# Hybrid encoder step: the sample rows of the even output projection taken out of the third sweep and into the first, in plain fp32; sample scores in three parts; the last output tile in two halves

### What is the reference?

```python
# even layer (ya, yb: 1024 columns each)
o = einsum('ble,ed->bld', concatenate([ya, yb], axis=-1), w_out)   # 2048 x 1024
x = x + rmsnorm(o, g_post)
# odd layer, for each of 8 heads; sample queries see 256 cached keys and 32 new ones
s = einsum('blhd,bshd->bhls', q, k_all) * scale + (f_q - f_k)
p = softmax(where(key_pos <= q_pos, s, -inf))
out = einsum('bhls,bshd->blhd', p, v_all)
y = x + rmsnorm(einsum('ble,ed->bld', silu(z) * out, w_out), g_post)
```

### Which lines change?

The sample rows no longer take part in the third sweep, which has two tiles a unit instead of three. In the first sweep each unit gets four fp32 matmuls (`out_sample`) for them, on the raw weights: 32 stationary columns, 256 moving columns, each into its own 32 partitions of bank 4. The reload of a raw slot waits for these as well. ScalarE copies the result to SBUF at unit 15. The sample rows' norm, residual and pre-norm are put between the units 39 to 45 of the third sweep. The sample scores of heads 0 to 6 are computed in three matmuls of 96 keys, each into its own 32 partitions of one bank, instead of one of 288. The last tile of the final output takes its mean ahead of its gain, and is combined and stored in two halves.

```diff
@@ sync: raw weight slots
             if idx >= W_OE + 2 and idx < W_F:
                 sp.wait_ge(S("oe_lo"), idx - 1 - W_OE)
+            if idx >= W_OE + 2 and idx < W_OE + 18:
+                sp.wait_ge(S("smp_mm"), idx - 1 - W_OE)
...
-            if u == 45:
-                sp.wait_ge(S("oe_lo"), 40)
+            if u == 39:
+                sp.wait_ge(S("oe_lo"), 34)
                 x_again(SMP)
@@ tensor
+    PART = D // 4
+    def sample_part(q):
+        return PB[4][q * DEC:(q + 1) * DEC, 0:PART]
+    PART3 = (PAST + DEC) // 3
+    def sample_scores(k):
+        return PB[3][k * DEC:(k + 1) * DEC, 0:PART3]
...
-                if t != SMP:
-                    mm(out, ysl[:, own], wh[:, cols], start=False, stop=False)
+                mm(out, ysl[:, own], wh[:, cols], start=False, stop=False)
...
+        def out_sample(u):
+            k = u % 16
+            pe.wait_ge(S(f"w_raw{u % 2}"), loads_of_slot(tile_no(W_OE + u, 1, 0)))
+            y = YB[:, k, SEQ:TOK] if k < 8 else YA[:, k - 8, SEQ:TOK]
+            raw = WRAW[:, (W_OE + u) % 2, :, :].rearrange("p k c -> p (k c)")
+            for q in range(4):
+                last = mm(sample_part(q), y, raw[:, q * PART:(q + 1) * PART], start=k == 0, stop=k == 15)
+            last.then_inc(S("smp_mm"), 1)
...
-            tiles = range(3 * sweep, 3 * sweep + 3)
+            tiles = range(3 * sweep, min(3 * sweep + 3, NB))
...
                 units_ready(u)
+                if 0 < u < 16:
+                    out_sample(u)
...
-        for j, t in ((2, SMP), (0, 6), (1, 7)):
+        for j, t in ((0, 6), (1, 7)):
...
+            if b == NB and not masked:
+                for k in range(3):
+                    cols = slice(SEQ + k * PART3, SEQ + (k + 1) * PART3)
+                    mm(sample_scores(k), q, KALL[:, cols], stop=k < 2)
+                mm(sample_scores(2)[:, PART3 - DEC:PART3], IDENTB[0:rows, 0:rows], MASKD[0:rows, 0:rows],
+                   start=False).then_inc(S("sc_mm"), 1)
+                return
@@ scalar
-            return copy(high[:, 0:2 * P + DEC], src[:, 6 * P:TOK])
+            return copy(high[:, 0:2 * P], src[:, 6 * P:SEQ])
...
+            if u == 15:
+                act.wait_ge(S("smp_mm"), 16)
+                copy(SMPS[:, :], PB[4][:, 0:PART]).then_inc(S("smp_out"), 1)
...
+                if u == 39:
+                    squares(SMP)
+                if u == 40:
+                    squares_sample()
+                if u == 41:
+                    root(SMP)
+                if u == 44:
+                    squares_x1(SMP)
+                    root_x1(SMP)
...
-        squares(SMP)
-        squares_sample()
         squares(6)
-        root(SMP)
         root(6)
         squares(7)
         split_high(tile_no(W_QKVZ, 1, 0))
-        squares_x1(SMP)
         squares_x1(6)
-        root_x1(SMP)
@@ vector
+                if u == 39:
+                    gained(SMP)
+                if u == 40:
+                    mean(SMP)
+                if u == 43:
+                    residual(SMP)
+                if u == 44:
+                    mean_x1(SMP)
+                if u == 45:
+                    normed_x1(SMP)
-        gained(SMP)
         gained(6)
-        mean(SMP)
         mean(6)
-        residual(SMP)
         gained(7)
         mean(7)
         residual(6)
-        mean_x1(SMP)
-        normed_x1(SMP)
...
-        for h in range(6, 18):
+        for h in range(6, 17):
             out_gained(h)
             if h % 2 == 1:
                 out_mean(h // 2)
                 out_rows(h // 2)
+        out_mean(8)
+        out_gained(17)
+        out_rows(8, parts=2)
```

More of the change, by code:

```diff
@@ L253, in hybrid_trunk @@
     YSL3 = at("YSLD", ys_at + 3 * P * 4, [P, 3 * P], f32r)
+    SMPS = at("SMPS", ys_at + 6 * P * 4, [P, D // 4])
     r = Region(A_R5, A_W)
@@ L612, in _ @@
             dst = y_sample[0] if b == SMP else y_prompt[0][b * P:(b + 1) * P, :]
-            sp.wait_ge(S("y_done"), n + 1)
-            sp.dma_start(dst, X1T[n % 2][0:rows, :]).then_inc(S(f"y_stored{n % 2}"), 16)
+            parts = 2 if n == len(FINAL) - 1 else 1
+            for c in range(parts):
+                cols = slice(c * (D // parts), (c + 1) * (D // parts))
+                sp.wait_ge(S("y_done"), n + 1 + c)
+                sp.dma_start(dst[:, cols], X1T[n % 2][0:rows, cols]).then_inc(S(f"y_stored{n % 2}"), 16)
             if n + 2 < len(FINAL):
@@ L621, in _ @@
         for name, n in (("ssd_stored", 16), ("conv_stored", 6), ("gv_stored", 1), ("lf_stored", 2),
-                        ("k_stored", 16), ("v_stored", 16), ("y_stored0", 5), ("y_stored1", 4)):
+                        ("k_stored", 16), ("v_stored", 16), ("y_stored0", 6), ("y_stored1", 4)):
             sp.wait_ge(S(name), 16 * n)
@@ L1091, in _ @@
                             pe.wait_ge(S("s_read"), 24)
+                        if t == 3:
+                            pe.wait_ge(S("smp_out"), 1)
                         if t >= 4:
@@ L1096, in _ @@
                             pe.wait_ge(S("h1_lo"), 6)
-                    out_step(t, u, j).then_inc(S("p_chunk"), 1)
+                    out_step(t, u, j).then_inc(S("p_chunk"), 2 if t == NB - 1 else 1)
+                if u == 0:
+                    out_sample(u)
         units_ready(46)
         units_ready(47)
-        for j, t in ((2, SMP), (0, 6), (1, 7)):
+        for j, t in ((0, 6), (1, 7)):
             out_step(t, 46, j)
-            out_step(t, 47, j).then_inc(S("p_chunk"), 2)
+            out_step(t, 47, j).then_inc(S("p_chunk"), 3)
         w_f = tile_no(W_F, 1, 0)
@@ L1656, in squares @@
             for c in range(2):
-                act.wait_ge(S("p_chunk"), 3 * (W_OE + 16 * (t // 3) + 15) + t % 3 + 1 if t < 6 else 3 * (W_OE + 46) + 2 * (place(t) - 5))
-                bank = PB[PAIRS[t % 4][c]]
                 if t == SMP:
-                    copy(OGT[2][0:DEC, c * HALF:(c + 1) * HALF], bank[DEC:2 * DEC, :]).then_inc(S("o_sq"), 1)
-                else:
+                    act.wait_ge(S("oe_lo"), 33)
+                    copy(OGT[2][0:DEC, c * PART:(c + 1) * PART], SMPS[c * DEC:(c + 1) * DEC, :]).then_inc(S("o_sq"), 1)
+                else:
+                    act.wait_ge(S("p_chunk"), 3 * (W_OE + 16 * (t // 3) + 15) + t % 3 + 1 if t < 6
+                                else 3 * (W_OE + 46) + 3 * (t - 5))
+                    bank = PB[PAIRS[t % 4][c]]
                     wait(act, "o_sq", 2 * place(t) + c)
                     if t == 6:
-                        act.wait_ge(S("s_sq"), 1)
+                        act.wait_ge(S("x1_sq"), 7)
                     act.activation(JUNK[:, c * HALF:(c + 1) * HALF], bank[:, :], ACT.Square,
@@ L1669, in squares_sample @@
             act.wait_ge(S("o_g"), 14)
-            act.wait_ge(S("x1_sq"), 6)
+            act.wait_ge(S("x1_sq"), 5)
+            act.wait_ge(S("o_sq"), 12)
             act.activation(JUNK[0:DEC, :], OGT[2][0:DEC, :], ACT.Square, accum_out=OSA[0:DEC, SMP:SMP + 1]) \
@@ L1683, in squares_x1 @@
             wait(act, "x1_sq", place(t))
-            act.wait_ge(S("o_sq"), 6 * (t // 3) + 4 + 2 * (t % 3 == 2) if t < 6 else 18)
+            if t == 5:
+                act.wait_ge(S("s_sq"), 1)
+            act.wait_ge(S("o_sq"), 6 * (t // 3) + 4 + 2 * (t % 3 == 2) if t < 6 else 14 if t == SMP else 18)
             act.activation(JUNK[0:rows, :], src[0:rows, :], ACT.Square, accum_out=OSX[0:rows, t:t + 1]) \
@@ L2259, in lows @@
             else:
-                tt(YSL[u % 3][:, 0:2 * P], src[:, 6 * P:SEQ], high[:, 0:2 * P].bitcast(f32), ALU.subtract)
-                last = tt(high[:, 2 * P + DEC:2 * P + 2 * DEC], src[:, SEQ:TOK], high[:, 2 * P:2 * P + DEC].bitcast(f32),
-                          ALU.subtract)
+                last = tt(YSL[u % 3][:, 0:2 * P], src[:, 6 * P:SEQ], high[:, 0:2 * P].bitcast(f32), ALU.subtract)
             if u >= 2:
@@ L2279, in gained @@
                 bank = PB[PAIRS[t % 4][c]]
-                dve.wait_ge(S("o_sq"), 2 * place(t) + c + 1)
+                dve.wait_ge(S("o_sq"), 2 * place(t) + (2 if t == SMP else c + 1))
                 if t == SMP:
-                    tt(og[0:DEC, cols], bank[0:DEC, :], og[0:DEC, cols], ALU.add).then_inc(S("o_g"), 1)
+                    q = 2 + c
+                    dve.tensor_copy(og[0:DEC, q * PART:(q + 1) * PART], SMPS[q * DEC:(q + 1) * DEC, :]).then_inc(S("o_g"), 1)
                 else:
@@ L2463, in turn_steps @@
                     key0, width = (SEQ, PAST + DEC) if i == NB else (0, (i + 1) * P)
-                    own = width if not project else width - rows
-                    n = (own + 511) // 512
+                    parts = project and i == NB
+                    own = width - rows if project and not parts else width
+                    step = PART3 if parts else 512
+                    n = (own + step - 1) // step
                     diagonal = SB[0:rows, own:width]
-                    if project:
+                    if own == width:
```

(28 more changed lines are left out.)

### What does the profiler show before the change?

How to read it: one execution, slowest core, us unless ns; L and a number is a source line. 1 busy time by engine, 2 the same in 40 slices (tenths; PEclk the granted TensorE clock), 3 DMA queues, 4 the chain that set the end, 5 groups by cost and what they waited for, 6 DMA issues and landing times.

```text
span 1557.1 us, 26394 instructions
## 1 busy us (share of the span) xinstructions
PE 1526.9 (98%) x9409; PEld 1413.2 (91%) x9409; DVE 830.2 (53%) x1921; ACT 675.4 (43%) x1258; POOL 444.6 (29%) x268
## 2 busy tenths in 40 slices
PE   7999999999999999999999899999999999999998
PEld 6999999999999999988888898999999999988786
DVE  5547777776884231446475244545454554545532
ACT  6434443443233322345465344544454545455321
POOL 1214544452121111244343231322222222314200
PEclk9999999999999999999999999999999999999999
DMA  5122122213102111254456446624241424213122
GB/s 156 43 71 75 61 86 79 73 33 98 42 27 58 41 40 40 69 185 152 162 187 144 62 76 46 76 47 70 36 75 42 68 43 72 47 59 143 55 99 72
DMA packets 129513, 121.11 MB, mean 78 GB/s; under 512 B 10291, under 2 KB 113293, under 8 KB 129453
## 3 DMA queue, kind: packets, MB, share of 16 engines
q1 hardware_dynamic: 129452, 120.32, 31.7%
HBM read 101.64 MB, written 18.66 MB: 77 GB/s over the span
## 4 chain that ended last, share of the span: by engine, by line
PE 90%; ACT 4%; DVE 3%; issue 2%; DMA 0%; POOL 0%; SPq 0%; ACTq 0%; DVEq 0%; POOLq 0%
PE PB L767 85%; PE PB L771 5%; ACT L1358 1%; ACT L1826 1%; DVE SB L1955 0%; ACT SB L1920 0%; ACT WH L1352 0%; DVE XT L1958 0%; DVE M L1958 0%; ACT SQJ L1392 0%; DMA XS<-in_x_prompt_dram 0%; DMA WOR<-in_w_out_odd_dram 0%; DVE XS L1955 0%; DVE ST L1958 0%; POOL WL L633 0%
## 5 line engine op out<-in xcount | busy, mean ns | idle before, releaser
L767 PE MATMUL PB<-HH,WH 128*128 128x352 f32 x1872 | 626.5, 335 | 2.6 <-DVE HL L1951 1.6
L767 PE MATMUL PB<-HH,WL 128*128 128x352 f32 x1872 | 602.3, 322 | 0.0
L767 PE MATMUL PB<-HL,WH 128*128 128x352 f32 x1872 | 601.4, 321 | 0.0
L767 PEld LDWEIGHTS PB<-HH,WH 128*128 128x128 f32 x1872 | 351.9, 188 | 17.2 <-issue 9.2
L767 PEld LDWEIGHTS PB<-HL,WH 128*128 128x128 f32 x1872 | 352.9, 189 | 5.8 <-issue 3.3
L767 PEld LDWEIGHTS PB<-HH,WL 128*128 128x128 f32 x1872 | 352.1, 188 | 0.0
L633 POOL TENSOR_TENSOR WL<-WRAW,WH 128x1024 fp32r<-128x1024 f32 x81 | 199.3, 2460 | 525.6 <-ACT WH L1352 518.8
L1352 ACT ACTIVATE WH<-WRAW 128x1024 fp32r<-128x1024 f32 x112 | 118.0, 1053 | 14.4 <-DMA WRAW<-in_w_out_even_dram 6.3
L1920 ACT ACTIVATE SB<-SB,small 128x128 f32<-128x128 f32 (+8 forms) x72 | 53.9, 748 | 105.9 <-DVE small L1955 105.9
L767 PE MATMUL PB<-PT,VTOK 128*128 128x128 f32 (+2 forms) x624 | 81.5, 274 | 0.0
L767 PEld LDWEIGHTS PB<-PT,VTOK 128*128 128x128 f32 (+1 forms) x624 | 78.3, 191 | 1.5
(11 more groups left out here) (316 smaller groups left out, 2424.7 us busy)
## 6 DMA issues: line engine op xcount, KB each, us to landing
WRAW<-in_w_out_even_dram SPq DMA_DIRECT2D x48, 512.0 KB, 3.5
WRAW<-in_w_in_even_dram SPq DMA_DIRECT2D x44, 512.0 KB, 3.8
WRAW<-in_w_in_odd_dram SPq DMA_DIRECT2D x32, 512.0 KB, 8.2
ACSB<-acs_rows SPq DMA_DIRECT2D x16, 528.0 KB, 5.3
NFB<-nf_rows SPq DMA_DIRECT2D x8, 656.0 KB, 3.8
XS<-in_x_prompt_dram SPq DMA_DIRECT2D x8, 512.0 KB, 6.3
XT<-in_x_prompt_dram SPq DMA_DIRECT2D x8, 512.0 KB, 5.2
x_rows<-OG SPq DMA_DIRECT2D x8, 512.0 KB, 5.8
```

The costliest lines, as they stand in the source:

```text
L767: return pe.matmul(out, lhsT, rhs, start=start, stop=stop)
```

### How long did it take before?

| what | value |
|---|---|
| median of 3 runs | 1559.44 us |
| profiled execution, time and span | 1558.85 us, 1557.1 us |
| busy share of the span | TensorE 98%, its weight loads 91%, VectorE 53%, ScalarE 43%, GpSimd 29% |
| chain that ended last | TensorE 90%, ScalarE 4%, VectorE 3% |
| mean granted TensorE clock | 0.998 of full speed |
| TensorE waits from 670 to 905 us | 2.0 us for XT (VectorE), 1.6 us for HL (VectorE), 1.6 us for INC (VectorE), 0.6 us for FRAW (ScalarE); none for weights |
| DMA from 800 to 858 us | 16 engines 59% busy, 155 GB/s |
| end: last matmul issued, last VectorE operation issued, end of span | 1550.20, 1552.68, 1557.1 us |

### What was expected?

The prediction took TensorE, 98% busy, to bound the kernel where the change acts. Its terms, -6 + 8 - 3 - 2 - 1 = -4 us, gave 1555.4 us, with a range of 1548.5 to 1561.0.

### What happened to the run time?

Slower: a run takes 1.0% more time than it did.

The change made the kernel slower: 1576.39 us (median of 4 runs, 1574.43 to 1576.79) against 1559.78 us of the kernel before on the same chip (1559.19 to 1561.85). The ratio is 1.0102, with a 95% interval of 1.0084 to 1.0119. The profiled execution has a span of 1572.7 us, against 1557.1.

A forecast was written before the change was run, and what follows sets the result against it.

The forecast's parts named there:

- Added groups, 8 us: First sweep: 16 groups of four overlapping narrow fp32 matmuls, each group net about 0.5 us, add 8 us.
- TensorE never waiting for weights: In the sweeps: TensorE is 98% busy and never waits for weights; no separate size was given.
- Third sweep, 6 us gained: Third sweep: 14.7 us of sample matmuls go, but weights then bound it at about 3.35 us a unit; 6 us gained.
- Behind the third sweep, 3 us gained: Behind the third sweep: sample work leaves VectorE and ScalarE, which TensorE waited for some 5 us; 3 us gained.
- Sample scores 2 us, end 1 us: Sample scores save some 0.3 us in each of seven heads, 2 us; the end's shorter chain and half store save 1 us.
- The strongest other way: First sweep: four 32-column groups overlap only by two, 7 to 8 us longer, about 1563 us; slower by over 0.2%: chance 0.15.

### Why was the prediction wrong?

The prediction said 1555.4 us, 4 us less than before; the kernel took 1576.4. The main cause is the first sweep: the sample rows' fp32 matmuls, put there, cost 21.8 us by the trace, where 8 us were counted (12.8 us for the matmuls, 6.8 us of waits, 1.7 us of slow clock, 0.5 us unexplained), and with 15 of the 16 groups and their waits taken out the kernel took 1558.7 us. What they take out of the third sweep, 14.7 us of matmuls, gave back only 4.1 us, since TensorE stopped there for 7.3 us and lost 3.4 us more to a slow clock. Term by term:

- *Added groups, 8 us.* The mechanism was right: narrow fp32 matmuls into different partitions overlap, all four of them (0.57 us a group with four, 0.55 with two; 1571.1 and 1572.1 us for the kernels). The size was off: each group also lengthens the steps ahead of it and behind it from 0.23 to 0.32 and 0.34 us, and costs 0.80 us instead of 0.5, so 12.8 us for 16. With the wrong wait mended, taking 15 groups out saved 12.4 us; 15 x 0.80 us and the 2.1 us wait that went with them would be 14.1.
- *Waits of these groups, not counted at all.* This is the step that failed outright. The prediction spoke of TensorE never waiting for weights, and took the new wait in `out_sample` for free. That wait names slot u % 2 of the two raw slots, the buffers that the weights are loaded into, while the unit's weights lie in slot (45 + u) % 2, so an odd unit waits for the load of the next one. TensorE stood 3.71 us in unit 1 and 1.93 us in unit 5, and after the longer of the two ran at a mean granted clock of 0.62 for 4.5 us. With that one name mended the kernel took 1571.1 us, 5.3 us less. Of the rest, 2.1 us is a wait for the weights of unit 2: the raw slot can be loaded again only when the new matmuls have read it. 1.2 us are waits for ScalarE at the start of the second sweep, 0.7 of them for its copy of the sample rows' bank.
- *Third sweep, 6 us gained.* Measured 4.1. The prediction said that a unit's 2.76 us of matmuls would not be reached, since two raw slots allow one unit in some 3.35 us. That was right in the main: ScalarE waited 9.9 us for weights there, against 0.7 before, and without its slow clock the sweep would have taken 3.40 us a unit. But TensorE never waited for the weights themselves. It stopped for 1.13, 1.95 and 4.23 us where it turns (transposes) tiles 3, 4 and 5 of the sweep before; the longest stop is for a norm step that stands behind the weights' low parts in VectorE's order. And the slow clock behind these stops, 3.4 us, stood in no term: without it the sweep would have given back 7.5 us. So that 6 and 4.1 lie close is in part luck. With loads of half the size, 2.7 instead of 3.5 us each, the third sweep became 5.4 us shorter, 3.4 of them by the clock, which did not fall. With the sample rows' norm moved out of it, it became no shorter (57.2 against 56.4 us; 52.1 against 53.0 without the slow clock of each).
- *Behind the third sweep, 3 us gained.* Measured 0.2. The prediction took VectorE's and ScalarE's work for what TensorE waited for. The waits stayed (1.0 us for the pre-normed rows, 1.6 for their low part, 0.6 and 1.6 us in the forget gates), and of the some 5 us that were counted only 4.5 had been there. The first of them hangs on a load: tile 7's rows for the residual are issued when the sweep ends and took 9.6 us to land (9.5 before), and VectorE, rid of the sample rows, stood idle for 6.45 us until they were there. With the sample rows' norm put back there, the kernel took 1577.6 us, 1.2 us more, which is not clear of the noise.
- *Sample scores 2 us, end 1 us.* Measured 1.7 and 0.8 in the trace (the 1.7 us is all that lies between the forget gates and the last tile); together, alone on the kernel before, 1.7 us less (ratio 0.9989).
- *The strongest other way* named in the prediction, groups that overlap only by two, with 1563 us, was the wrong one: four groups overlap as two do. The time ended on that side, but by 0.3 us more a group, by waits, by the slow clock behind them, and by what the third sweep kept.

Summed over: 0.5 ahead of the first sweep + 21.8 - 4.1 - 0.2 - 1.7 - 0.8 = 15.5 us of the 15.6 us between the spans. The 0.5 us ahead of the first sweep is not explained.

### What carries over to other kernels?

Work moved to another place pays there in full and is paid back only as far as the old place was bound by it: ask of the place that gets shorter what will set its pace next (here two buffers with a load of 3.5 us, and one engine's order behind them), and with which lead it enters. A stop of TensorE can cost more than its length: three stretches of slow clock behind stops cost 5.1 us here. Work taken from an engine gains nothing where that engine then waits for a load, here one of 9.6 us. A new reader of a buffer adds two costs beside its own time, its wait and the later release of the buffer; check the index of each such wait against the numbering of the loads, since one that comes too late by a unit shows only as time. A short group of another shape between long rows of matmuls costs its edges as well, here 0.2 us on 0.57.

### What did the runs show of the hardware that was not expected?

- Four fp32 matmuls of 32 columns into four groups of partitions took 0.57 us, two of them 0.55 us; the change to and from them cost 0.2 us more.
- A TensorE wait of 3.71 us was followed by 4.5 us at a mean granted clock of 0.62; one of 4.23 us by 5 us at 0.66 (853 to 858 us). Two stops of 1.13 and 1.95 us, which ended at 824.17 and 829.95 us, were followed by a mean clock of 0.69 from 829 to 834.5 us. A single one of 1.93 us, and one of 2.10 us in the kernel that waits for the right raw slot, were followed by matmuls at the full rate.
- A load of 256 KB into 128 partitions took 2.7 us and one of 512 KB 3.5 us: half the bytes saved 0.8 us.
- One load of 512 KB issued at the end of the third sweep took 9.6 us to land, and 9.5 us in the kernel before.
- Three VectorE operations that started while a subtraction ran on GpSimd took 1.0 to 1.1 us longer than the same shapes elsewhere in the sweep (2.31 and 2.29 against 1.27 us, 1.78 against 0.69). That the one causes the other is not shown.
